# A differential attention mixer: values product in column halves for two heads, and the norm of its output taken on turned outputs

**Trace summary.** The page is one execution under the profiler, slowest core; times in us unless marked ns, Lnnn a source line. Parts: engine busy times, 40 slices in busy tenths (PEclk is TensorE's granted clock), DMA queues, the critical chain, the costliest instruction groups (busy, mean ns, idle before and its releaser), DMA issues.

```text
span 1502.0 us, 23032 instructions
## 1 busy us (share of the span) xinstructions
PE 1452.8 (97%) x8862; PEld 1284.0 (85%) x8862; DVE 692.6 (46%) x1259; ACT 416.7 (28%) x1028; POOL 274.2 (18%) x428
## 2 busy tenths in 40 slices
PE   5999999999999989999999999999999999999997
PEld 3988888777878876678989898999999998989895
DVE  6325763666534246435452525353444434352516
ACT  5123445555546576523101010101000000101013
POOL 7214554433332122225000000000000000000002
PEclk9999999999999999999999999999999999999998
DMA  6211012100021032110411101011111111100003
GB/s 208 79 60 57 16 29 68 48 17 15 15 71 36 16 102 110 29 43 1 140 52 34 56 28 56 28 56 30 54 42 42 56 46 38 56 28 28 0 0 133
DMA packets 90480, 75.91 MB, mean 51 GB/s; under 512 B 5671, under 2 KB 83016, under 8 KB 90396
## 3 DMA queue, kind: packets, MB, share of 16 engines
q1 hardware_dynamic: 90412, 75.00, 16.3%
HBM read 64.06 MB, written 10.77 MB: 50 GB/s over the span
## 4 chain that ended last, share of the span: by engine, by line
PE 91%; DVE 3%; POOL 2%; ACT 2%; issue 1%; DMA 1%; SPq 0%; DVEq 0%; ACTq 0%; POOLq 0%
PE acc L775 25%; PE acc L777 24%; PE acc L776 24%; PE acc L922 6%; PE acc L946 3%; PE acc L984 3%; PE acc L968 2%; POOL xlo L1627 1%; PE acc L790 1%; PE acc L1092 1%; DVE low_z L1411 1%; DVE acc L1414 1%; PE acc L841 0%; PE acc L860 0%; DMA x_in<-in_x_prompt_dram 0%
## 5 line engine op out<-in xcount | busy, mean ns | idle before, releaser
L775 PE MATMUL acc<-ohi,gu_hi 128*128 128x384 f32 (+1 forms) x1056 | 344.9, 327 | 1.8 <-issue 1.8
L777 PE MATMUL acc<-ohi,gu_lo 128*128 128x384 f32 (+1 forms) x1056 | 344.8, 327 | 0.0
L776 PE MATMUL acc<-olo,gu_hi 128*128 128x384 f32 (+1 forms) x1056 | 344.7, 326 | 0.0
L1291 ACT ACTIVATE silu<-acc 128x384 f32<-128x384 f32 (+1 forms) x66 | 31.3, 474 | 640.1 <-PE acc L777 640.1
L775 PEld LDWEIGHTS acc<-ohi,gu_hi 128*128 128x128 f32 x1056 | 198.8, 188 | 2.7 <-issue 2.2
L776 PEld LDWEIGHTS acc<-olo,gu_hi 128*128 128x128 f32 x1056 | 198.8, 188 | 0.4
L777 PEld LDWEIGHTS acc<-ohi,gu_lo 128*128 128x128 f32 x1056 | 198.9, 188 | 0.0
L1548 DVE TENSOR_TENSOR prod<-acc,silu 128x384 f32<-128x384 f32 (+1 forms) x66 | 35.3, 535 | 338.2 <-ACT silu L1291 338.2
L1568 DVE TENSOR_TENSOR x<-acc,x 128x512 f32<-128x512 f32 x198 | 134.4, 688 | 69.1 <-PE acc L777 64.4
L1618 POOL TENSOR_SCALAR meansq<-sumsq 128x1 f32<-128x1 f32 (+1 forms) x27 | 9.5, 350 | 808.1 <-ACT sq_junk L1120 770.6
L777 PE MATMUL acc<-dn_hi,h_lo 128*128 128x512 f32 x352 | 137.1, 389 | 0.0
(11 more groups left out here) (206 smaller groups left out, 2444.9 us busy)
## 6 DMA issues: line engine op xcount, KB each, us to landing
win_raw<-in_w_in_dram SPq DMA_DIRECT2D x22, 512.0 KB, 3.9
gu_raw<-in_w_gate_dram SPq DMA_DIRECT2D x22, 512.0 KB, 3.9
gu_raw<-in_w_up_dram SPq DMA_DIRECT2D x22, 512.0 KB, 4.7
down_raw<-in_w_down_dram SPq DMA_DIRECT2D x22, 512.0 KB, 3.9
x_in<-in_x_prompt_dram SPq DMA_DIRECT2D x8, 512.0 KB, 7.0
wo_raw<-in_w_out_dram SPq DMA_DIRECT2D x8, 512.0 KB, 3.8
x<-in_x_prompt_dram SPq DMA_DIRECT2D x8, 512.0 KB, 4.9
out_dram<-y_out SPq DMA_DIRECT2D x8, 512.0 KB, 2.6
```

The lines of the kernel that those rows point to most:

```text
L775: pe.matmul(out, a_hi, b_hi, start=first, stop=False)
L776: pe.matmul(out, a_hi, b_lo, start=False, stop=False)
L777: return pe.matmul(out, a_lo, b_hi, start=False, stop=last)
L1291: act.activation(silu[:, q % 2, 0:n], bank(2 * (q % 2), n), ACT.Silu).then_inc(silu_done, 1)
```

**Starting point.**

| what | value |
| --- | --- |
| median of 3 runs | 1504.8 us |
| profiled execution | 1503.8 us |
| span in its profile | 1502.0 us |
| mean granted TensorE clock | 0.988 |
| TensorE busy | 1452.8 us (97%) |
| VectorE busy | 692.6 us (46%) |
| ScalarE busy | 416.7 us (28%) |
| GpSimd busy | 274.2 us (18%) |

**Task.**

```python
def diff_block(q, q_pos, k, v, k_pos, t5_table, lam):
    ...
    s = jnp.einsum('bqhmd,bkhmd->bmhqk', qf, kf) * C_QK_DIM ** -0.5
    ...
    p = jax.nn.softmax(jnp.where(mask, s + bias, -jnp.inf), axis=-1)
    w = p[:, 0] - lam * p[:, 1]
    return jnp.einsum('bhqk,bkhd->bqhd', w, v.astype(F32))

# in token_mix: a norm over the 64 values of each row and head
    oc = rms_norm(oc, p['c_subln_g'][l]) * (1.0 - lam_init)
    o = jnp.concatenate([u.reshape(b, t, -1) for u in (oa, ob, oc, od)], axis=-1)
    return jnp.einsum('bte,ed->btd', o, p['w_out'][l]), ...
```

**Change tried.** C's values product becomes that of the other mixers: `values_turned` for two heads, each in one half of the output columns, in every second round. One round later ScalarE squares the unscaled turned output (128 x rows), TensorE multiplies it by a block matrix of 1/64 (the mean square of each head, on all its 64 partitions) and adds, by a second product with the identity, eps times the squared row sum, which GpSimd has written to `eps_sum`. ScalarE copies the result to SBUF, GpSimd raises the 128 x rows tile to the power -1/2 in place, and VectorE multiplies output, gain and root into `qT["C"]`, a round later. The turning of `o_rows` on TensorE and its copy on VectorE are gone, as are the three small operations on GpSimd for each unit. `room` gives C's rounds 0.22 for each block where it had 0.33, which moves fills between C's rounds.

```diff
-    own = w / 600 + job.blocks * (0.33 if job.mixer == "C" else 0.43)
+    own = w / 600 + job.blocks * (0.22 if job.mixer == "C" else 0.43)
...
+    def valued_at(r):
+        us = units_at(r - V_LAG)
+        if us and units[us[0]][0].mixer == "C":
+            return [us[0] - 1, us[0]] if units[us[0]][0].head % 2 else []
+        return us
+
+    def rooted_at(r):
+        us = units_at(r - V_LAG - 1)
+        return valued_at(r - 1) if us and units[us[0]][0].mixer == "C" else []
+
+    def finished_at(r):
+        us = rooted_at(r)
+        if us and us[1] == last_unit["C"]:
+            return us
+        us = rooted_at(r - 1)
+        return us if us and us[1] != last_unit["C"] else []
...
TensorE
-            def values(u):
-                pe.wait_ge(out_done, outs[u - 1])
...
-                    mm = pe.matmul(bank(6, 64, job.rows, 64 * (u % 2)), turned_of(u)[0:w, t, 0:job.rows],
-                                   value_rows(job, t), start=t == 0, stop=t == job.blocks - 1)
-            def turn_out(u):
...
-                for t in range(2):
-                    mm = pe.transpose(bank(4 + n % 2, job.rows, at=t * P),
-                                      o_rows[0:job.rows, (u // 4) % 2, t * P:(t + 1) * P],
-                                      ident[0:job.rows, 0:job.rows])
+            def mean_square(us):
+                n = units[us[0]][0].rows
+                k = (us[0] - first_c) // 2
+                if k == 0:
+                    pe.wait_ge(part_ready, 3)
+                pe.wait_ge(c_squared, k + 1)
+                pe.wait_ge(eps_ready, us[1] - first_c + 2)
+                at = 6 * 512 + P
+                pe.matmul(acc[:, at:at + n], sum_part[:], c_sq[:, 0:n], start=True, stop=False)
+                mm = pe.matmul(acc[:, at:at + n], eps_sum[0:n, k % 2], ident[0:n, 0:n], start=False, stop=True)
+                mm.then_inc(c_mean, 1)
...
+                if rooted_at(r):
+                    mean_square(rooted_at(r))
+                if valued_at(r):
+                    values_turned(valued_at(r))
...
ScalarE
-                act.activation(c_junk[0:n], bank(6, 64, n, 64 * (u % 2)), ACT.Square,
-                               scale=row_inv[0:n, job.n:job.n + 1], accum_out=c_var[0:n, 1:2]).then_inc(cvar_sum, 1)
+            def c_square(us):
+                n, k = units[us[0]][0].rows, (us[0] - first_c) // 2
+                act.wait_ge(pv_done, us[1] + 1)
+                if k:
+                    act.wait_ge(c_mean, k)
+                act.activation(c_sq[:, 0:n], bank(6, n), ACT.Square).then_inc(c_squared, 1)
+
+            def move_mean(us):
+                n, k = units[us[0]][0].rows, (us[0] - first_c) // 2
+                act.wait_ge(c_mean, k + 1)
+                if k >= 2:
+                    act.wait_ge(out_done, outs[us[0] - 3])
+                act.copy(c_root[:, k % 2, 0:n], bank(6, n, P, P)).then_inc(c_moved, 1)
...
VectorE
-                dve.scalar_tensor_tensor(dst, src, c_var[0:n, 4:5], subln[0:n], ALU.mult, ALU.mult)\
-                    .then_inc(out_done, 1)
+            def output_normal(us):
+                job, n, k = units[us[0]][0], units[us[0]][0].rows, (us[0] - first_c) // 2
+                dve.wait_ge(c_rooted, k + 1)
+                dve.scalar_tensor_tensor(qT["C"][:, job.q_tile, job.q_col:job.q_col + n], bank(6, n), subln[:, 0:1],
+                                         c_root[:, k % 2, 0:n], ALU.mult, ALU.mult).then_inc(out_done, 1)
...
             for r in range(rounds + 1):
+                if finished_at(r) and not rooted_at(r):
+                    output_normal(finished_at(r))
                 if r < NR and pairs[r][0].mixer != "A":
                     for job in pairs[r]:
                         maximum(job)
...
+                if finished_at(r) and rooted_at(r):
+                    output_normal(finished_at(r))
-                    dve.tensor_copy(qT[job.mixer][:, :, job.q_col:job.q_col + job.rows], src).then_inc(o_copied, 1)
...
GpSimd
-                pool.tensor_scalar(c_var[0:n, 2:3], c_var[0:n, 1:2], 1.0 / 64, EPS, ALU.mult, ALU.add)\
-                pool.tensor_tensor(c_var[0:n, 3:4], c_var[0:n, 2:3], minus_half[0:n, 0:1], ALU.pow)\
-                pool.tensor_tensor(c_var[0:n, 4:5], c_var[0:n, 3:4], row_inv[0:n, job.n:job.n + 1], ALU.mult)\
+                    k, h = (u - first_c) // 2, u % 2
+                    if k >= 2 and h == 0:
+                        pool.wait_ge(c_mean, k - 1)
+                    pool.tensor_scalar(eps_sum[0:n, k % 2, 64 * h:64 * h + 64], eps_col[0:n], row_sum[0:n, a.n:a.n + 1],
+                                       row_sum[0:n, a.n:a.n + 1], ALU.mult, ALU.mult).then_inc(eps_ready, 1)
+
+            def root_of_mean(us):
+                n, k = units[us[0]][0].rows, (us[0] - first_c) // 2
+                pool.wait_ge(c_moved, k + 1)
+                part = c_root[:, k % 2, 0:n]
+                pool.tensor_tensor(part, part, minus_half[:, 0:1].to_broadcast([P, n]), ALU.pow).then_inc(c_rooted, 1)
...
                         for u in units_at(r):
                             inverse_sums(u)
+                if rooted_at(r):
+                    root_of_mean(rooted_at(r))
```

More of the change, by code:

```diff
@@ L267, in units_at @@
         return pair_units[r] if 0 <= r < NR else []
-    def block_at(r):
-        return next((u for u in units_at(r) if units[u][0].head == 3 and units[u][0].mixer == "C"), None)
+    def valued_at(r):
[12 more added lines that the diff above has]
+        return us if us and us[1] != last_unit["C"] else []
     def batches_of(u, late):
@@ L282, in build @@
     for r in range(rounds):
-        if block_at(r - O_LAG) is not None:
-            batches[("o", block_at(r - O_LAG))] = len(batches)
         for late in range(2):
@@ L287, in build @@
                 for b in batches_of(u, late):
-                    batches[("p", u, b)] = len(batches)
+                    batches[(u, b)] = len(batches)
     in_order = sorted(batches.items(), key=lambda kv: kv[1])
-    p_index = {n: i for i, n in enumerate(n for key, n in in_order if key[0] == "p")}
-    o_index = {n: i for i, n in enumerate(n for key, n in in_order if key[0] == "o")}
-    last_batch_of_unit = {key[1]: n for key, n in in_order if key[0] == "p"}
+    last_batch_of_unit = {key[0]: n for key, n in in_order}
     base, before = {}, {}
@@ L331, in build @@
         lam = sb("lam", [P, 8])
-        c_var = sb("c_var", [P, 12])
-        c_junk = sb("c_junk", [P, 64])
+        c_var = sb("c_var", [P, 4])
+        eps_col = sb("eps_col", [P, 64])
+        c_root = sb("c_root", [P, 2, P])
         lam_in = sb("lam_in", [P, 128])
-        subln = sb("subln", [P, 64])
+        subln = sb("subln", [P, 1])
         row_inv = sb("row_inv", [P, NJ])
@@ L379, in build @@
         BIAS_SLOT = {"C": 0, "D": 1, "B": 0}
-        o_rows = place_at(33280, "o_rows", [P, 2, 256])
+        c_sq = place_at(33280, "c_sq", [P, P])
+        eps_sum = place_at(33408, "eps_sum", [P, 2, P])
+        sum_part = place_at(33664, "sum_part", [P, P])
         k_rows = place_at(33792, "k_rows", [P, 512])
@@ L462, in build @@
         pt_copied = sem("pt_copied")
-        o_copied = sem("o_copied")
         pv_done = sem("pv_done")
@@ L467, in build @@
         inverted = sem("inverted")
[L468 to L471, removed]
+        eps_ready = sem("eps_ready")
+        part_ready = sem("part_ready")
+        c_squared = sem("c_squared")
+        c_mean = sem("c_mean")
+        c_moved = sem("c_moved")
+        c_rooted = sem("c_rooted")
         cache_moved = sem("cache_moved")
@@ L553, in turned_of @@
             return {"B": probs_t_B, "D": probs_t_D}.get(units[u][0].mixer, probs_t)[:, u % 2]
[L555 to L560, removed]
         def fill_bank(n):
             return 4 + n % 3 if n < NE else 7
[L566 to L569, removed]
+        outs = {u: u // 2 + units[u][0].head % 2 for u in range(NU)}
         inv_count = {}
@@ L655, in _ @@
             sp.dma_start(sinks[:], bass.AP(b_sinks.tensor, 0, [[0, P], [1, 4]])).then_inc(consts_in, 16)
-            sp.dma_start(subln[:], bass.AP(c_subln_g.tensor, 0, [[0, P], [1, 64]])).then_inc(consts_in, 16)
+            for k in range(2):
+                sp.dma_start(subln[64 * k:64 * k + 64], bass.AP(c_subln_g.tensor, 0, [[1, 64], [1, 1]]),
+                             allow_slow_non_contiguous=True).then_inc(consts_in, 16)
             sp.dma_start(lam_in[:], bass.AP(c_lambda.tensor, 0, [[0, P], [1, 128]])).then_inc(consts_in, 16)
@@ L940, in turn_probs @@
                 for b in batches_of(u, late):
-                    n = batches[("p", u, b)]
+                    n = batches[(u, b)]
                     if n >= 2:
-                        wait_batch(pe, n - 2)
+                        pe.wait_ge(pt_copied, n - 1)
                     for t in range(4 * b, min(4 * b + 4, job.blocks)):
@@ L956, in value_rows @@
                 return v_rows[m][0:w, NT - 1 if job.i == SAMPLE else job.first + t, v]
-            def values(u):
```

(68 more changed lines are left out.)

**Predicted.** GpSimd's root was to bound mixer C: 16 full pairs at 22 us and two at about 14 make 380 us in place of 202, +180 us. Likeliest 1700 us; 8 in 10 range 1488 to 1745 us.

**Outcome.** The kernel now needs 25.4% more time.

The changed kernel takes 1885.92 us (median of 4 runs, 1884.06 to 1886.78) where the one before took 1504.28 us in the same comparison: ratio 1.2537, 95% interval 1.252 to 1.2554. It is 381.6 us slower.

A forecast was written before the change was run, and what follows sets the result against it.

The forecast's parts named there:

- the side: Whole kernel: slower by over 0.2%, chance 0.64; within 0.2%, 0.03; faster by over 0.2%, 0.33.
- the ring: Mixer C: VectorE's next maxima wait for the root, TensorE's next values product for the output, the next root for that product's squares.
- the root's price: GpSimd in mixer C: the power over 128 columns takes 14.7 us or somewhat more, one per pair of heads.
- the overlap: Mixer C: of 11 us a pair, about half can run beside the root, so a pair takes 22 us.
- A power of many columns costs by the column, the root is not hidden, and GpSimd comes to bound C: Mixer C: each further column costs about 0.11 us, engines wait for the root, and nearly idle GpSimd becomes the bound.
- 0.11 us a column, 14.7 us a root: GpSimd's power: 634 ns for one column, 745 for two, extended as 0.63 + 127 x 0.11 = 14.7 us for 128.
- The rest of the loop is 6 to 7 us, as about half of a pair's work runs beside the root: Mixer C: besides the root, 6 to 7 us of each pair's loop remain, estimated from 202 us over 18 pairs.
- TensorE gains about 13 us, for 1491 us if the root is cheap: TensorE in C: values product saves about 21 us, turned blocks some 2, mean products add 10; time near 1491 us.
- The other side that was named: GpSimd's root: long tiles run under some 30 ns a column, root 4 us fits a round, about 1490 us; faster chance 0.33.

**Why the prediction had the side and the ring right, and the root's price and the overlap wrong.**

The forecast was 1700 us, with 1745 us as its upper end; the kernel takes 1885.9 us, where the one before took 1504.3. The main cause of the loss is the power -1/2 over 128 columns on GpSimd: 20.73 us for each full pair of heads, 352.7 us for all 18 pairs. Beside these 352.7 us TensorE was busy for 15.4 us, ScalarE for 3.0 and VectorE for none. With a multiplication of the same tiles in its place the kernel took 1517.9 us, 368.0 us less.

- **A power of many columns costs by the column, the root is not hidden, and GpSimd comes to bound C:** right. The power took 5.43, 10.52 and 20.73 us over 32, 64 and 128 columns. With the power over half of the columns the kernel took 1713.4 us: its roots were 173.5 us shorter, and it gave back 172.6. That GpSimd was nearly idle before was a misreading, as it was busy for 87.0 of C's 202 us; nothing in the sum hung on it.
- **0.11 us a column, 14.7 us a root:** this step failed in size. The price is 0.16 us. For 18 roots the forecast stood for 16 x 14.7 + 2 x 7.6 = 250 us; measured were 352.7, so 102 us came from here. Most of that lay in how the rows before were read. The 634 ns for one column and 745 for two are means, and a few drawn-out executions (up to 1.4 us; why, no run shows) pull them up, the one column more than the two. The trace of the kernel before, in a stretch with the power of two columns alone and in stretches with the power of one column alone (minimum/median/maximum in ns):

```profile
L1656 POOL TENSOR_TENSOR row_inv<-row_sum,minus_one x16: 693/694/951, 235.4 to 300.0; 128x2 f32<-128x2 f32 x16
```

```profile
L1656 POOL TENSOR_TENSOR row_inv<-row_sum,minus_one x34: 541/549/1355, 434.4 to 555.7; 128x1 f32<-128x1 f32 x30, 64x1 f32<-64x1 f32 x4
...
L1673 POOL TENSOR_TENSOR c_var<-c_var,minus_half x36: 542/557/1088, 238.3 to 427.6; 128x1 f32<-128x1 f32 x32, 64x1 f32<-64x1 f32 x4
```

  By the medians the second column costs 694 - 549 = 145 ns, which gives an estimate of 0.55 + 127 x 0.145 = 19.0 us for 128 columns, some 8% under the 20.73 measured, and some 323 us for the 18 roots. The last line is the power -1/2 itself on one column: its 557 ns beside 549 for the power -1 show no dearer price for this exponent. The multiplication here is of that order (0.40 us with its fixed part), and the power lies some 50 times above it, so the price of a multiplication did not carry over to a power.
- **The rest of the loop is 6 to 7 us, as about half of a pair's work runs beside the root:** this step failed outright. The forecast's 380 us for C held 130 us beside the roots, where C had taken 202, so it counted 72 us as hidden. Measured, C less its roots took 226.5 us, 12.6 us a pair, where the same stretch of C took 193.0 us before, 10.7 us a pair: next to nothing was hidden, and 33.5 us came on top. These 105 us are as much of the miss as the price of the root. The forecast had the ring right, but still took half of the work in it as free to overlap. By program order the root stood behind the next round's scores, maxima, exponentials and inverses, and so it began when nearly all other work was already spent. With the root ahead of them, the power left as it is, the kernel took 1832.2 us: 53.7 us of the loss was this order. Even so only 3.0 us a pair were gained, not the 4 to 5 that the forecast counted.
- **The clock:** it was not in the forecast at all. Beside the full roots TensorE's granted clock was 0.52 to 0.68, near the 1.2 GHz level for most of the time; in the 24 records of the values product behind a root it was 0.50 and they took 2.83 us, and where TensorE had been kept at work through the pause it was 1.00 and they took 1.53 us. That kernel took 1866.7 us, 19.2 us less than the changed one though it did more. Set against the 368.0 us that the multiplication gave back, the roots' own time less 18 x 0.4 us accounts for 345.5; that the clock is most of the other 22.5 is inferred from these 19.2. The Trainium skill, TensorE: Matmul & The Clock Gate, Part 1, says that the slow level is the default and that activity releases it; the trace agrees by those records.
- **TensorE gains about 13 us, for 1491 us if the root is cheap:** this step failed too. Without the power the kernel took 1517.9 us, 14.3 us over the one before. The values product did shrink, from 42.0 to 22.2 us of TensorE's time, and the 3.0 us for turning the output blocks are gone; but the 36 products of the mean took 8.7 + 7.1 = 15.8 us where 10 were put down, 0.44 us each and not 0.27. That leaves 7.0 us by these rows, while TensorE's whole busy time fell only from 1452.8 to 1450.5 us; where the other 4.7 us went isn't shown. And TensorE waited 13.2 us for outputs before the next values product. With the earlier order and the multiplication together 1506.9 us remain, 0.18% over the kernel before: 11.0 us were the order of the output. What holds the last few microseconds wasn't isolated. TensorE waits 6.6 us for VectorE's combined probabilities (3.0 before) and 3.0 us for the squares; the moved fills were not tried by themselves.

The other side that was named, a root of about 4 us and 1490 us in all, would not have come about in this order even with a root of 0.4 us.

**What to carry to other kernels.**

Before an operation is widened from one column to a tile, measure its price on the wide shape: here a power on GpSimd was paid by the column. If only short operations are at hand, take the price of a column from their medians or minima and not from the means of their groups: here the medians gave 0.145 us, the means 0.11, and the wide tile 0.16. Where an engine's operation closes a ring between the engines, its full length is paid, and what can run beside it is set by the place in each engine's program order as well as by the data it needs: here that place was 53.7 of 381.6 us. A pause of TensorE costs more than its length when the work after it starts at the slow clock.

**What the runs showed of the hardware that was not expected.**

- GpSimd's power costs 0.16 us a column of 128 partitions, 20.73 us for 128 columns with hardly any spread (median 20.730 us, largest 20.734), while the same instruction as a multiplication takes 0.40 us. The power -1/2 on one column took 0.56 us (median), about the same as the power -1 (0.55). The eighteen roots of the changed kernel (minimum/median/maximum in ns):

```profile
L1673 POOL TENSOR_TENSOR c_root<-c_root,minus_half x18: 10533/20730/20734, 246.7 to 804.2; 128x128 f32<-128x128 f32 x16, 128x64 f32<-128x64 f32 x2
```

- Filling about two thirds of each pause of TensorE brought nothing: 13.66 us of products followed by 6.5 idle us left the work after it as slow as 20 idle us did (2.83 us for the 24 records in both, at a granted clock of 0.50). Only when the products reached to the end of the pause did that work take 1.53 us.
- 24 records of the values product need 1.53 us at a granted clock of 1.00 and 2.83 at 0.50, behind a pause, a factor of 1.85, close to the two levels' 2.
